# Router logits with the narrow router weights as the stationary operand, in four column groups

### What is the reference?

```python
D_MODEL, N_EXPERTS, TOP_K = 1024, 16, 2

def moe(h, router_w, router_b, w_gate, w_up, w_down):
    t = h.reshape(B * L, D)
    scores = jax.nn.sigmoid((t @ router_w).astype(jnp.float32))
    sel = (scores + router_b).reshape(-1, N_EXPERT_GROUPS, EXPERTS_PER_GROUP)
    group_score = lax.top_k(sel, TOP_K)[0].sum(-1)
    g_best = jnp.argmax(group_score, axis=-1)
    ...
    hid = jax.nn.silu(jnp.einsum('nd,edf->nef', t, w_gate)) * jnp.einsum('nd,edf->nef', t, w_up)
    y = jnp.einsum('nef,efd->nd', hid * gates[:, :, None], w_down)

# per layer, in _trunk:
        x = x + g1 * mix                      # mix ends with @ na_w_out or @ sg_w_out
        h = modulate(x, norm2_g[layer], sh2, sc2)
        x = x + g2 * moe(h, router_w, router_b, ...)
```

### Which lines change?

The router weights, padded with zeros from 16 to 32 columns, become the stationary operand and the 128 transposed token columns move. Four channel chunks go to four groups of 32 TensorE columns, so one bank collects four partial sums, expert by token, in 128 partitions; two rounds cover the eight chunks. ScalarE copies that bank to SBUF (`group_sums`), and one product with a stacked identity (`fold_groups`) transposes it back and adds the groups (`sum_groups`). It is issued after the first two chunks of the next half of the projection, and in the last tile after `indices`. The partial sums take a job of their own ("l") in the ring of five banks; the weights move to another place in `UV`, and VectorE clears them before it writes them.

```diff
--- before.py
+++ after.py
@@ -89,7 +89,7 @@
 EVEN, ODD = HD // 2 + 1, HD // 2 - 1
 Z_IN, CACHE_IN, SG_IN = 32, 64, 112
 U_STEPS = ["x", "s", "o0", "o1", "e0", "e1"]
-RC_N = 281 + MAXOV + PLACES + NTILE + 4 * RANKED
+RC_N = 281 + E + MAXOV + PLACES + NTILE + 4 * RANKED
 
 
 
@@ -175,7 +175,10 @@
                 if (t, b) == (TT - 1, 1):
                     add(("r", layer, t, 0), "act")
                 add(("o", layer, t, b), "dve")
+                if t and b == 0:
+                    add(("l", layer, t - 1), "act")
         add(("r", layer, TT - 1, 1), "dve")
+        add(("l", layer, TT - 1), "act")
 
     for h in range(2):
         add(("tc", h), "dve" if h else "act")
@@ -413,8 +416,10 @@
         triu, ones, tokid = const(P), const(P), const(TT)
         rank4, rank16, oi, iota, tile_lo = const(4), const(E), const(MAXOV), const(PLACES), const(NTILE)
         ranks, expert_no, first_row, room = const(RANKED), const(RANKED), const(RANKED), const(RANKED)
-
-        rw2 = UV[:, 3200:3456].rearrange("p (q c e) -> p q c e", q=2, c=DC)
+        fold_groups = const(E)
+
+        rw2 = UV[:, 1280:1792].rearrange("p (q c e) -> p q c e", q=2, c=DC)
+        group_logits = UV[:, 1024:1280].rearrange("p (b n) -> p b n", b=2)
         shift_rows = UV[0:2, 3456:3472]
         shifts = UV[:, 3472:3504].rearrange("p (q e) -> p q e", q=2)
 
@@ -1003,8 +1008,12 @@
                     act.wait_ge(logits_ready, TT * layer + t + 1)
                     nc.scalar.activation(score[:, t, :], lgs[t % 2], ACT.Sigmoid).then_inc(scored, 1)
 
+                def group_sums(t):
+                    copy_job(("l", layer, t), group_logits[:, t % 2, :], jbank(("l", layer, t))[:, 0:P])
+
                 for t in range(TT):
                     if t:
+                        group_sums(t - 1)
                         sigmoids(t - 1)
                     if t == TT - 1:
                         router_rows(t)
@@ -1012,6 +1021,7 @@
                     square_sum((2 * layer + 1) * TT + t)
                     if t < TT - 1:
                         router_rows(t)
+                group_sums(TT - 1)
                 sigmoids(TT - 1)
             def experts(layer):
                 def read_xt(e, b, n):
@@ -1360,8 +1370,9 @@
                     if t < TT - 1:
                         tt(earlier, earlier, both, ALU.add)
 
+                link(nc.vector.memset(rw2.rearrange("p q c e -> p (q c e)"), 0.0))
                 for q in range(2):
-                    nc.vector.tensor_tensor(rw2[:, q, :, :], rw,
+                    nc.vector.tensor_tensor(rw2[:, q, :, 0:E], rw,
                                             mod2[layer][:, 1, :, q].unsqueeze(2).to_broadcast([P, DC, E]), ALU.mult)\
                         .then_inc(router_set, 1)
                 dve.wait_ge(rc_in, 16 * (layer + 1))
@@ -1872,14 +1883,24 @@
                     transposes(("r", layer, t, h), [X[:, t, P * (4 * h + i):P * (4 * h + i + 1)] for i in range(4)])
 
                 def logits(t, h):
+                    key = ("l", layer, t)
                     wait_read(pe, ("r", layer, t, h))
                     pe.wait_ge(router_set, 4 * (layer + 1))
-                    for cc in range(4 * h, 4 * h + 4):
+                    if h == 0:
+                        job_free(pe, key)
+                    for j in range(4):
+                        cc = 4 * h + j
                         rows = last_router_rows[:, cc, :] if (t, h) == (TT - 1, 0) else HT[:, cc, P * t:P * (t + 1)]
-                        last = mm(logit_sum[:, t, :], rows, rw2[:, cnd(t), cc, :],
-                                  start=cc == 0, stop=cc == DC - 1)
+                        last = mm(jbank(key)[32 * j:32 * j + 32, 0:P], rw2[:, cnd(t), cc, :], rows, start=h == 0,
+                                  stop=h == 1)
                     if h:
-                        last.then_inc(logits_done, 1)
+                        last.then_inc(job_done, 1)
+
+                def sum_groups(t):
+
+                    wait_read(pe, ("l", layer, t))
+                    mm(logit_sum[:, t, :], group_logits[:, t % 2, :], fold_groups, start=True, stop=True)\
+                        .then_inc(logits_done, 1)
 
                 def positions(t):
                     pe.wait_ge(rc_in, 16 * (layer + 1))
@@ -1932,10 +1953,13 @@
                         logits(t - 1, 1)
                     if t >= 2:
                         indices(t - 2)
+                    project_half(t, 1, range(0, 2))
+                    if t:
+                        sum_groups(t - 1)
                     if t < TT - 1:
-                        project_half(t, 1, range(DC))
+                        project_half(t, 1, range(2, DC))
                     else:
-                        project_half(t, 1, range(0, 5))
+                        project_half(t, 1, range(2, 5))
                         router_transposes(t, 0)
                         project_half(t, 1, range(5, DC))
                     if t:
@@ -1944,6 +1968,7 @@
                 router_transposes(TT - 1, 1)
                 logits(TT - 1, 1)
                 indices(TT - 2)
+                sum_groups(TT - 1)
                 for h in range(2):
                     wait_read(pe, ("o", layer, TT - 1, h))
                     wait_read(pe, ("r", layer, TT - 1, h))
@@ -2366,7 +2391,7 @@
         order = [np.triu(np.ones((P, P)), 1), np.ones((P, P)), np.arange(P)[:, None] + P * np.arange(TT)[None],
                  np.arange(4, 0, -1), np.arange(E, 0, -1), np.arange(MAXOV), np.arange(PLACES), P * np.arange(NTILE),
                  np.array(RANK_AT[layer]), np.arange(FIXED, E), np.array(plan.first_row[FIXED:]),
-                 32 * np.array(QUARTERS[layer][FIXED:])]
+                 32 * np.array(QUARTERS[layer][FIXED:]), np.tile(np.eye(32, E), (4, 1))]
         at = P + RC_N * layer
         for a in order:
             rc[:, at:at + a.shape[-1]] = a
```

### What did one profiled run look like?

How to read it: one execution, slowest core, us unless ns; L and a number is a source line. 1 busy time by engine, 2 the same in 40 slices (tenths; PEclk the granted TensorE clock), 3 DMA queues, 4 the chain that set the end, 5 groups by cost and what they waited for, 6 DMA issues and landing times.

```text
span 1027.7 us, 11350 instructions
## 1 busy us (share of the span) xinstructions
PE 959.2 (93%) x4312; PEld 462.3 (45%) x4312; DVE 422.3 (41%) x946; ACT 178.4 (17%) x377; POOL 153.5 (15%) x153
## 2 busy tenths in 40 slices
PE   2799998998799999999997899999999999999997
PEld 0333343765555554443442443433645555444432
DVE  0201148146635667433335603500326567422337
ACT  4211100066511101111111510000120101111100
POOL 4000064028600001000004200100000001000003
PEclk9799999979999989999999899999999989999999
DMA  9968743644340066999988516634161047999968
GB/s 351 405 217 328 295 161 110 237 137 131 99 180 21 21 251 261 359 421 416 414 353 292 183 50 226 246 114 173 41 257 41 21 178 290 363 425 422 422 277 304
DMA packets 67964, 243.92 MB, mean 237 GB/s; under 512 B 7376, under 2 KB 22512, under 8 KB 49472
## 3 DMA queue, kind: packets, MB, share of 16 engines
q1 hardware_dynamic: 42032, 201.18, 49.6%
q0 software_dynamic: 8528, 27.99, 7.3%
q10 hardware_dynamic: 17344, 13.96, 4.4%
HBM read 215.00 MB, written 27.33 MB: 236 GB/s over the span
## 4 chain that ended last, share of the span: by engine, by line
PE 81%; DMA 7%; DVE 5%; issue 3%; ACT 2%; POOL 2%; SPq 1%; POOLq 0%; DVEq 0%; ACTq 0%
PE bank L1853 23%; PE bank L1865 14%; PE bank L1987 13%; PE bank L2001 7%; PE bank L1824 4%; PE bank L1810 3%; DMA ring<-in_ada_w 3%; PE bank L1894 2%; PE bank L1978 2%; DMA ring<-in_moe_w_up 2%; DMA bz<-in_ada_w 1%; PE bank L1879 1%; PE bank L2268 1%; DVE bz L1297 1%; DMA y_rows<-uv 1%
## 5 line engine op out<-in xcount | busy, mean ns | idle before, releaser
L1853 PE MATMUL bank<-ring,h_feat 128*128 128x512 f32 x560 | 251.9, 607 | 7.9 <-ACT h_feat L976 3.1
L1853 PEld LDWEIGHTS bank<-ring,h_feat 128*128 128x128 f32 x560 | 106.6, 194 | 149.5 <-issue 143.9
L1865 PE MATMUL bank<-ring,h_feat 128*128 128x512 f32 x320 | 150.3, 621 | 0.0
L1987 PE MATMUL bank<-ring,uv 128*32 128x512 f32 (+2 forms) x592 | 142.6, 599 | 3.1 <-ACT uv L1019 2.1
L1865 PEld LDWEIGHTS bank<-ring,h_feat 128*128 128x128 f32 x320 | 61.0, 198 | 67.7 <-issue 67.6
L1987 PEld LDWEIGHTS bank<-ring,uv 128*32 128x32 f32 (+2 forms) x592 | 46.4, 129 | 70.1 <-issue 66.4
L2001 PE MATMUL bank<-ring,uv 128*32 128x512 f32 (+2 forms) x296 | 72.7, 596 | 1.2 <-issue 0.6
L1542 DVE TENSOR_TENSOR uv<-uv,bank 128x256 f32<-128x256 f32 x25 | 10.5, 420 | 128.9 <-ACT uv L1027 128.9
L894 POOL TENSOR_SCALAR h_tok<-h_tok 128x384 f32<-128x384 f32 (+1 forms) x40 | 44.2, 1114 | 65.6 <-DVE h_tok L1715 65.5
L918 POOL DMA_INDIRECT uv<-h_rows,small x23 | 21.7, 946 | 196.8 <-PE bank L1978 159.5
L1987 PE MATMUL bank<-bz,uv 128*64 128x512 f32 (+1 forms) x112 | 49.4, 594 | 0.0
(11 more groups left out here) (279 smaller groups left out, 1165.7 us busy)
## 6 DMA issues: line engine op xcount, KB each, us to landing
bz<-in_ada_w SPq DMA_DIRECT2D x12, 2048.0 KB, 7.4
ring<-in_moe_w_gate SPq DMA_DIRECT2D x20, 1024.0 KB, 12.7
ring<-in_moe_w_up SPq DMA_DIRECT2D x20, 1024.0 KB, 14.8
ring<-in_moe_w_down SPq DMA_DIRECT2D x20, 1024.0 KB, 16.0
ring<-in_ada_w SPq DMA_DIRECT2D x8, 2048.0 KB, 15.4
h_tok<-in_moe_w_down SPq DMA_DIRECT2D x12, 1024.0 KB, 16.0
y_rows<-uv SPq DMA_DIRECT2D x23, 512.0 KB, 15.9
ring<-in_na_w_in SPq DMA_DIRECT2D x4, 2048.0 KB, 15.1
```

The source lines that it names most:

```text
L1853: last = mm(jbank(key)[:, :], HT[:, cc, P * t:P * (t + 1)], w[:, cc, :], start=cc == 0, stop=cc == DC - 1)
L1865: last = mm(jbank(key)[:, :], HT[:, cc, P * t:P * (t + 1)], blk_ap(("out", layer, b))[:, cc, :], start=cc == 0, stop=cc == DC - 1)
L1987: last = mm(bank[2][32 * q:32 * (q + n), :], XT[:, b, cc, 32 * q:32 * (q + n)], w[:, :, cc, :], start=cc == 0, stop=cc == DC - 1)
```

### How fast was the old version?

| | |
|---|---|
| time, median of 3 runs | 1031.87 us (1031.0 to 1033.13) |
| profiled execution, its own time | 1029.52 us |
| its span | 1027.7 us |
| mean granted TensorE clock | 0.968 |
| PE busy | 959.2 us (93%) |
| DVE busy | 422.3 us (41%) |
| ACT busy | 178.4 us (17%) |
| chain that ended last | PE 81%, DMA 7%, DVE 5%, issue 3%, ACT 2%, POOL 2% |
| out projection in that chain (L1865) | 14% |
| logits in that chain (L1879) | 1% |

### Did it help?

The edit saved 1.1% of the run time.

The changed kernel takes 1018.03 us (median of 4 runs, 1017.09 to 1022.95) against 1031.46 us (4 runs, 1031.0 to 1033.13) for the kernel before in the same comparison: ratio 0.989, 95% interval 0.9863 to 0.9917.

What follows compares the result with a forecast made beforehand. TensorE was taken to bound the output stage, VectorE's picking chain just fitting beside it. Eight tiles at 0.86 us gave 6.9 us, less two last-tile folds of 0.22: 6.4 us net, so 1025.6 us, between 1023.0 and 1029.3.

Steps and rivals of the forecast that it cites:

- The products take 0.7 us in place of 1.78, the fold 0.22, net 0.86 a tile: Output stage, TensorE: 16 logits instructions at 0.045 us each, two fold instructions added; 6.9 us less over eight tiles.
- its 6.4 us: Whole kernel: net gain forecast, 6.9 us from eight tiles less 0.22 us for the fold in each layer's last tile.
- Nothing is gained in the last tile: Last tile of each layer: TensorE waits for VectorE anyway, so no gain, and the fold adds 0.22 us twice.
- The logits come later by the fold, and VectorE can just bear it: Output-stage tile: logits about 3.9 us after the first half instead of 1.78; picks at about 348.4, before positions at 349.21.
- Products that do not overlap, and logits too late for VectorE, make it slower, about 1036 us: Output stage: products stay at 0.11 us, fold costs 0.22 in ten tiles, logits 1 us late in eight; slower, chance 0.07.
- The gain reaches the end: Experts behind the output stage: they wait almost only for compute, so the 6.4 us net should reach the kernel's end.

### Why the prediction had the side right and half of the size

**The main cause.** The kernel became 13.4 us faster (1031.46 to 1018.03 us) by two terms of about equal size, both in the output stage. The router's products became cheaper: 0.8 to 1.0 us in each of eight tiles, 6.9 us. And the granted clock of TensorE no longer falls from 2.4 to 1.2 GHz in the middle of the stage: in the profiled execution before, four falls cost 1.7 us each, 6.8 us; after, the clock is 1.00 from the first logits to the last tile. The means of all executions agree: span times (1 - granted clock) was 30.4 us in 16 executions of the kernel before and 23.1 us in four of the changed one. In the middle of the stage layer 0 went from 63.17 to 56.31 us and layer 1 from 63.16 to 56.31; outside of these two stretches almost nothing is left (13.2 us between the spans, 13.7 in the stretches).

**"The products take 0.7 us in place of 1.78, the fold 0.22, net 0.86 a tile": held in its sum.** A tile's period went from 17.96 to 17.08 us, 0.88 less. The parts were off and cancelled: the products take 0.58 us (0.036 per instruction where 0.045 was expected), the fold 0.14, and 0.09 goes at each of two seams between full-width and narrow products: ahead of the logits (the eight projection instructions there take 3.52 us, against 3.44) and around the fold. The Trainium skill, "TensorE: Matmul & The Clock Gate", section on LDWEIGHTS, says that loading a stationary operand takes about its number of columns divided by 1.2, in ns; by that an estimate is 107 ns for 128 columns and 27 for 32. The traces' own load records last 192 ns for 128 columns and 110 ns for 32; their difference, 82 ns, agrees with the estimate's 80, the durations themselves do not. The products follow each other every 111 ns before and every 36 ns after; that the loads set this distance was not tested. "TensorEngine Tiling (Array Packing)", When to Use Tiling, in the Trainium skill advises this swap of stationary and moving operand, with column groups, where few columns move; the traces agree, with 3.1 times less for the products (1.78 to 0.58 us). The groups side by side are what does it: with the swapped operands in one group the same 32-column loads last 110 ns as well, but the 16 products took 1.86 us, and the kernel 1031.42 us.

**The step that failed: the sum was taken at one clock.** The prediction took the rows of an undisturbed tile, multiplied them by eight, and had no term for the clock: its 6.4 us are products and folds alone, against 13.4 measured. The profile showed one: the mean granted clock was 0.968, and behind the logits 16 projection instructions took 8.81 us in one tile and 7.11 in another. The prediction even quoted a slow figure: 0.47 us per out-projection instruction is the page's mean (150.3 us over 320), where an undisturbed tile has 0.43 (342.26 to 349.21 for 16). The falls were part of what the old products cost. When the kernel before issued the very same products in three pieces with projection between them, its tiles were 0.1 us longer and it was still 6.8 us faster (1023.88 against 1030.72 us), with the clock at 1.00 through the middle of both stages. Made three times over in the new form, which brings back the old period of 17.95 us, the products added just their own 0.87 us a tile (1025.31 us) and no fall in the middle of a stage. Put back in layer 1 alone, the old form had a fall there and none in layer 0 (1024.76 us). Over the traces, five stages with the 16-column products in one piece had seven falls in their middle (one of the five had none), and nine stages with 128 moving columns or with the products in pieces had none at all. The Trainium skill ("TensorE: Matmul & The Clock Gate", What's actually happening) describes a gate that sets the clock by how busy the engine has lately been. The traces agree in that the fall hangs on what the engine did just before it, and add that it came with the engine busy by the profile in 8.00 of 8.00 us, behind a run of products with 16 and 32 moving columns.

**Luck of the phase alone is out; phase still has a part.** A rival is that the change only moved the tiles to a period at which the falls miss them. With a longer tile of 18.83 us in place of 17.96 and the old products, the kernel took 1039.15 us (6 runs), where the added work and four falls lead, and its executions lost 29.5 us to the clock in the mean, as the kernel before. But its profiled execution had two falls in layer 1 and none in layer 0, and in every stage some runs of narrow products stay without a fall. So narrow products in one piece make the fall possible; in which tile it comes varies. What in the narrow run brings it down, its few columns or the gaps between them, these runs do not separate.

**"Nothing is gained in the last tile": held.** TensorE waits for VectorE there as before (0.94 us before indices, against 0.29). The clock falls in both kernels in this place, a different number of times in the two executions, and with that the last part, from the last tile's transposes to the experts, is 1.4 us shorter in layer 0 and 1.1 us longer in layer 1.

**"The logits come later by the fold, and VectorE can just bear it": held.** The fold ends 3.6 us after the first half, and VectorE waits 0.20 us for it. Its last picking operation ends at 345.50 and TensorE's positions start at 345.63 without a wait. VectorE in the changed kernel:

```profile
340.65 0.23 DVE L1329 SCALAR_TENSOR_TENSOR uv<-bank,small,uv 128x16 f32<-128x16 f32 x1 [0.20 <-PE bank L1902]
...
345.27 0.23 DVE L1359 TENSOR_SCALAR uv<-uv 128x32 f32<-128x32 f32 x1
```

**"Products that do not overlap, and logits too late for VectorE, make it slower, about 1036 us": neither came.** With one group in place of four the products did stay at 0.116 us each and VectorE waited 1.68 us for the logits, but its picks still ended 0.24 us before TensorE wanted them, and the kernel took 1031.42 us. The 1036 us do not come out of their own terms either: 2.2 us of folds in ten tiles and a wait of 1 us in each of eight would be 1031.87 + 10.2, about 1042 us.

**"The gain reaches the end": held.** From the end of layer 0's stage to the first logits of layer 1's the changed kernel takes 0.9 us more, behind layer 1's stage 0.8 us less.

### What carries over to other kernels?

Where one operand of a product has few columns, make it the stationary one and spread the chunks over column groups; the gain is in the groups side by side, and one cheap fold product pays for the layout. Before summing rows, compare equal groups of instructions in the timeline: where the same ones take 7.1 us here and 8.8 there, read the granted clock of both stretches, and count what the narrow products ahead of them cost in clock as part of their price. If the products can't be changed, spreading the same ones between wide ones may give back as much: it gave 6.8 us here for nothing but a new order.

### What did the runs show of the hardware?

- The granted clock fell from 1.00 to 0.50 without any idle time of TensorE, behind 2.6 to 2.8 us of unbroken products with 16 and 32 moving columns, and cost 1.7 us each time. Behind 2.9 us of unbroken products with 128 and 32 moving columns it did not fall.
- 16 instructions of 128 moving columns took 0.58 us in four column groups and 1.86 us in one, with equal weight loads; 48 in four groups took 1.45 us, 0.030 each.
- The fold product over 32 rows took more time than over 128 (0.32 against 0.14 us for two instructions between projection products).
